# Chunk stride of the ffn operand, and eight matmuls between its second and third unit

## The diff under test

The ffn phase reads its operand through `xc_hi` and `xc_lo`, views of the first 2048 elements of the same two tensors with chunks of 256 elements (1024 bytes), and the steps behind mix write it there. The other phases that use `xg_hi` and `xg_lo` keep 1152 bytes. Between unit 1 and unit 2 of ffn stand eight matmuls with unit 2's `w_hi`, on the same memory read with 1152 bytes between chunks; they write a bank that nothing reads until it is overwritten.

```diff
+        xc_hi, xc_lo = (t[:].rearrange("p c n -> p (c n)")[:, 0:DC * SEQ].rearrange("p (c n) -> p c n", c=DC) for t in (xg_hi, xg_lo))
...
-            first_two("ffn", xg_hi, xg_lo, SEQ, (xg_lo_done, 32), lambda: stats((acc_done, 44), acc))
+            first_two("ffn", xc_hi, xc_lo, SEQ, (xg_lo_done, 32), lambda: stats((acc_done, 44), acc))
+            high_ready("ffn", 0, 2)
+            for k in range(DC):
+                pe.matmul(banks[7][:, 0:SEQ], w_hi[:, (U0["ffn"] + 2) % HL, k * P:(k + 1) * P], xg_hi[:, k, 0:SEQ],
+                          start=k == 0, stop=k == DC - 1, skip_group_check=True)
             for j in range(2, 8):
-                whole("ffn", 0, j, xg_hi, xg_lo, SEQ)
+                whole("ffn", 0, j, xc_hi, xc_lo, SEQ)
             with pe.Fori(1, 5) as i:
                 for j in range(8):
-                    whole("ffn", i, j, xg_hi, xg_lo, SEQ)
+                    whole("ffn", i, j, xc_hi, xc_lo, SEQ)
             for j in range(4):
-                whole("ffn", 5, j, xg_hi, xg_lo, SEQ)
+                whole("ffn", 5, j, xc_hi, xc_lo, SEQ)
...
-                    act.activation(chunk(xg_hi, m), chunk(x, m), ACT.Copy, scale=gains(m)).then_inc(xg_hi_done, 1)
+                    act.activation(chunk(xc_hi if name == "mix" else xg_hi, m), chunk(x, m), ACT.Copy, scale=gains(m)).then_inc(xg_hi_done, 1)
...
-                    src = xg_hi[:, one(m), 0:SEQ].rearrange("p a n -> p (a n)")
-                    dst = xg_lo[:, one(m), 0:SEQ].rearrange("p a n -> p (a n)")
+                    src, dst = (chunk(t, m) for t in ((xc_hi, xc_lo) if name == "mix" else (xg_hi, xg_lo)))
```

## The program it belongs to

```python
h = rmsnorm_2(x, norm2_g[l])
x = x + (jax.nn.silu(h @ ffn_w1[l]) * (h @ ffn_w3[l])) @ ffn_w2[l]
return rmsnorm_2(x, norm_f_g)
```

## The kernel as it stood

| | |
|---|---|
| three runs, us | 1027.44, 1027.24, 1024.03 (median 1027.24) |
| profiled execution, us | 1026.5 |
| its span, us | 1024.6 |
| granted TensorE clock, mean | 0.985 |
| PE busy, us (share of the span) | 989.0 (97%) |
| DVE busy | 776.7 (76%) |
| ACT busy | 545.1 (53%) |
| share of PE in the chain that ended last | 88% |
| DMA, mean over the span | 217 GB/s |

### Profiler output for the unedited kernel

How to read it: one execution, slowest core, us unless ns; L and a number is a source line. 1 busy time by engine, 2 the same in 40 slices (tenths; PEclk the granted TensorE clock), 3 DMA queues, 4 the chain that set the end, 5 groups by cost and what they waited for, 6 DMA issues and landing times.

```text
span 1024.6 us, 19866 instructions
## 1 busy us (share of the span) xinstructions
PE 989.0 (97%) x7850; PEld 938.0 (92%) x7850; DVE 776.7 (76%) x1381; ACT 545.1 (53%) x897; POOL 1.9 (0%) x14
## 2 busy tenths in 40 slices
PE   4799999999999999999999999999999999999996
PEld 1479999999989899999999989898889999999996
DVE  4757976888767777668766889899987887777554
ACT  4248675444655568875544535468116565444343
POOL 0000000000000000000000000000000000000000
PEclk9689999999999999999999999999999999999998
DMA  9997797887464865554655336363445555555631
GB/s 378 421 420 308 280 372 306 310 329 274 132 204 114 304 247 179 192 170 160 213 202 200 125 127 243 112 223 122 162 162 196 178 178 200 198 177 192 205 125 42
DMA packets 35881, 222.29 MB, mean 217 GB/s; under 512 B 3883, under 2 KB 9180, under 8 KB 9436
## 3 DMA queue, kind: packets, MB, share of 16 engines
q1 hardware_dynamic: 35804, 221.22, 59.9%
HBM read 220.13 MB, written 1.07 MB: 216 GB/s over the span
## 4 chain that ended last, share of the span: by engine, by line
PE 88%; DVE 4%; ACT 3%; DMA 3%; issue 1%; SPq 0%; DVEq 0%; ACTq 0%
PE bank L595 23%; PE bank L601 22%; PE bank L596 22%; PE bank L927 11%; PE bank L976 3%; PE s_banks L624 2%; DMA mod_raw<-w_mod 1%; DVE w_lo L1408 1%; ACT w_hi L1047 1%; PE s_banks L976 1%; DMA raw<-weights 1%; DVE mod_raw L1459 1%; ACT ub L1148 1%; PE s_banks L595 0%; PE s_banks L596 0%
## 5 line engine op out<-in xcount | busy, mean ns | idle before, releaser
L1408 DVE TENSOR_TENSOR w_lo<-raw,w_hi 128x1024 fp32r<-128x1024 f32 x268 | 324.9, 1218 | 32.3 <-ACT w_hi L1047 29.9
L1047 ACT ACTIVATE w_hi<-raw 128x1024 fp32r<-128x1024 f32 x268 | 280.0, 1051 | 109.4 <-PE bank L601 103.1
L595 PE MATMUL bank<-xg_hi,w_hi 128*128 128x258 f32 (+1 forms) x1248 | 310.8, 286 | 1.3 <-DVE w_lo L1408 0.8
L596 PE MATMUL bank<-xg_lo,w_hi 128*128 128x258 f32 (+1 forms) x1248 | 306.2, 282 | 0.0
L595 PEld LDWEIGHTS bank<-xg_hi,w_hi 128*128 128x128 f32 x1248 | 236.1, 189 | 6.2 <-issue 5.1
L596 PEld LDWEIGHTS bank<-xg_lo,w_hi 128*128 128x128 f32 x1248 | 236.5, 190 | 0.2
L601 PE MATMUL bank<-xg_hi,w_lo 128*128 128x258 f32 (+1 forms) x1248 | 181.2, 283 | 0.3 <-DVE w_lo L1408 0.3
L601 PEld LDWEIGHTS bank<-xg_hi,w_lo 128*128 128x128 f32 x1248 | 162.9, 190 | 0.8 <-DVE w_lo L1408 0.8
L595 PE MATMUL bank<-hid_hi,w_hi 128*128 128x256 f32 x512 | 123.5, 279 | 0.0
L596 PE MATMUL bank<-hid_lo,w_hi 128*128 128x256 f32 x512 | 123.4, 279 | 0.0
L1811 DVE SCALAR_TENSOR_TENSOR y<-u,vec,y 128x256 f32<-128x256 f32 x240 | 98.5, 480 | 0.2
(11 more groups left out here) (238 smaller groups left out, 1259.5 us busy)
## 6 DMA issues: line engine op xcount, KB each, us to landing
raw<-weights SPq DMA_DIRECT2D x157, 1024.0 KB, 5.0
mod_raw<-w_mod SPq DMA_DIRECT2D x28, 1024.0 KB, 11.5
mod_raw<-w_dots SPq DMA_DIRECT2D x20, 1024.0 KB, 8.6
toep<-bias_by_distance SPq DMA_DIRECT2D x8, 256.0 KB, 5.4
x<-x_in SPq DMA_DIRECT2D x1, 1024.0 KB, 5.0
toep<-bias_by_distance SPq DMA_DIRECT2D x8, 128.0 KB, 3.9
y_out<-yout SPq DMA_DIRECT2D x4, 256.0 KB, 2.5
c_all<-c_row SPq DMA_DIRECT2D x1, 512.0 KB, 14.6
```

What stands on the lines that cost most here:

```text
L595: pe.matmul(dst, hi, r_hi, start=start, stop=False, skip_group_check=True)
L596: pe.matmul(dst, hi, r_lo, start=False, stop=False, skip_group_check=True)
L1047: act.activation(pool_w_hi[:, at, :] if name == "pool" and at < 2 else w_hi[:, at % HL, :], raw[:, slot, (at % 2) * UT * P:(at % 2 + 1) * ...
L1408: ve.tensor_tensor(lo, raw[:, slot, (at % 2) * UT * P:(at % 2 + 1) * UT * P], hi.bitcast(F32), ALU.subtract).then_inc(lo_done, 1)
```

## Expected

TensorE was taken to bound the stretch: eight matmuls add 0.94 us, units 0 and 1 save 0.2 us, the other 42 units and w2 stay, net +0.7 us; forecast 1027.5 us, range 1022.0 to 1029.5.

## On the chip

The edit hardly moved the run time (+0.16%).

The changed kernel takes 1028.47 us (median of 20 runs, 1027.14 to 1030.30), the kernel before 1027.34 us (20 runs, 1024.03 to 1029.36). The ratio is 1.0016, 95% interval 1.0008 to 1.0023: 0.8 to 2.4 us slower, within half a per cent. The ratio is formed from the single runs and isn't the quotient of the two medians, which is 1.0011.

What follows compares the result with a forecast made beforehand.

Steps and rivals of the forecast that it cites:

- TensorE bounds the stretch: In ffn units follow without a gap, so only the pace and number of TensorE's matmuls can move the end.
- Eight matmuls cost 0.94 us: Between units 1 and 2 of ffn, the eight added matmuls take 0.1175 us each, 0.94 us in all.
- Units 0 and 1 save 0.2 us: The first two ffn units follow mix and may save 0.10 us each, 0.2 us together.
- The other 42 units stay at about 2.82 us: The ffn units behind the eight matmuls save nothing from the new distance, staying at about 2.82 us each.
- matmuls at 1152 bytes leave the slow pace behind them: Of two stable paces at 1024 bytes, the eight 1152-byte matmuls pass on the slow one to ffn from unit 2.
- A stop lets the phase fall into the quick pace: A TensorE stop, as at w2's start, allows the quick pace at 1024 bytes; none follows the eight in ffn.
- w2 keeps its wait and its pace: The phase w2 behind ffn was to be unchanged, with its short wait at the start and its quick pace.
- The strongest way to the other side: ffn falls into the quick pace despite the eight, as mix does behind conv: 1023.7 us; no separate chance given.

## Review

### Why the prediction was right in time and direction, and where its mechanism missed

The prediction had the change cost a little: eight more matmuls for 0.94 us, a saving of 0.2 us in the first two units of ffn (the phase in which the change acts, 44 units of 24 matmuls), none in the other 42, no change that counts, 1027.5 us. Its own sum, 1027.2 + 0.7, gives 1027.9 us. Measured were 1028.47 us against 1027.34, a ratio of 1.0016 (1.0008 to 1.0023). Time and direction came right; that the 42 units would save nothing came right by luck, as the reason given for it doesn't hold.

The main cause of the outcome is that the change pays for eight matmuls and gets no quicker units in return. The eight take 0.94 us in the changed kernel's trace, and with them alone, the chunks left at 1152 bytes, the ratio is 1.0016 (1.0004 to 1.0028), the same as that of the whole change. The 42 units behind them take 2.826 us each with chunks 1024 bytes apart and 2.820 us with 1152, and the new distance alone gives a ratio of 1.0007 (0.9997 to 1.0016). These intervals are 1.5 us wide and more, so a share of w2, the phase behind ffn, may be in the time too; it is taken up below.

Point by point:

- *TensorE bounds the stretch, so only pace and number of matmuls count.* Right: TensorE is busy in 125.64 of the 125.64 us of ffn and in 62.15 of the 62.15 us of w2, and the granted clock is 1.00 there in both kernels.
- *Eight matmuls cost 0.94 us.* Right: 0.94 us in the timeline, and 125.47 - 124.53 = 0.94 us when they alone were added.
- *Units 0 and 1 save 0.2 us, at the pace of mix, the phase ahead of ffn (2.72 us a unit, 113.3 ns a matmul).* Mis-sized. From the first matmul of ffn to the end of unit 1 the trace shows 6.01 us (830.32 to 836.33) against 6.09 (829.92 to 836.01): 0.08 us. Their matmuls on the high weights, which read the high and low operand in turn, start every 116 to 117 ns, and those behind the norm's sum every 118 ns.
- *The other 42 units stay at about 2.82 us.* Right in size, 2.826 us.
- *Because matmuls at 1152 bytes leave the slow pace behind them.* This step failed. With the eight left out the units are just as slow (ffn 124.71 us, against 124.53 before the change), and in the changed kernel itself the matmuls between the norm's sum (a matmul that stands between the first six and the last two chunks of units 0 and 1) and the eight start every 118 ns already. The trace of the kernel before spoke against the step too, and the prediction named this as its way to the other side: there mix follows matmuls at 1152 bytes without a gap, and its first 64 matmuls, to 815.42 us, take 7.28 us, 113.8 ns each:

```profile
807.20 1.11 PE L601 MATMUL bank<-xg_hi,w_lo 128*128 128x256 f32 x8
808.14 0.28 PE L595 MATMUL bank<-act_hi,w_hi 128*128 128x256 f32 x1
...
815.42 1.07 PE L601 MATMUL bank<-act_hi,w_lo 128*128 128x256 f32 x8
```

What holds of the step is narrower: with eight matmuls at 1024 bytes in the same place the units ran at 2.77 us and ffn was 2.24 us shorter than in the changed kernel, in the one trace of it. No run left the norm's sum out, so whether it is what ends the quicker pace of units 0 and 1 isn't shown.

- *A stop lets the phase fall into the quick pace.* This failed as well. With a stop of 0.45 us behind the eight the units stayed at 2.82 us, and in w2 the same short stop as in the kernel before left the slow pace.
- *w2 keeps its wait and its pace.* Failed in the trace: the wait is there, but w2 takes 62.15 us instead of 59.84. This is the largest single difference between the two traces, 2.31 us, and the prediction held it to be nothing.
- *The strongest way to the other side, 1023.7 us with ffn at the pace of mix.* It didn't come. The quickest ffn of any trace had 2.77 us a unit, not 2.72.

What stays open: by the traces ffn and w2 together cost 1.11 + 2.31 = 3.42 us, while the timed runs put the whole at 0.8 to 2.4 us. Two things lie between. w2 behind 1152 bytes is sometimes slow as well (one trace of seven), so its 2.31 us don't count in full in a median. And the start of ffn lies between 826.9 and 831.2 us over eleven traces, 4.3 us apart, more than the whole difference. w2 was slow in all four traces with the new distance, one of each of four kernels; why, and how much of it is in the measured time, no run tells. What makes a phase with chunks 1024 bytes apart run at one pace or another stays open too.

### What to carry to other kernels

When one phase of a kernel is quicker than another for the same matmuls, the layout that it has and the other lacks is a guess at the cause, and a third phase that has the layout and is slow, as down0 was here (2.83 us a unit), says that the layout is not enough: try the layout by itself before anything is added to it. Look behind the place of the change as well, since a phase that the diff doesn't touch can change its pace and weigh more than the phase that was changed. Where single executions spread over 5 us and the stages behind a point, at one pace of their matmuls, repeat to 0.02 us, take the effect of a change in those stages from the lengths of the stages, and say beside it what the timed runs bear out.

### What the runs showed of the hardware that was not expected

Matmuls of 256 columns, each with its own 128x128 weights, run at one of a few steady spacings at the same granted clock of 1.00, and keep it for hundreds of matmuls: 528 matmuls of w2 in 59.84 us or in 62.14 us, that is 113.5 or 117.9 ns from start to start (over 527 gaps), in two executions of one kernel, so with the same code, operands and chunk distance. In w2 the spacing is set right behind the short stop at its start: that stop was followed by the quick spacing in six traces and by the slow one in five.

The Trainium skill, page "TensorE: Matmul & The Clock Gate", section "Back-to-back issue gap", gives the isolated gap of a warm matmul (at 2.4 GHz, the upper level of the clock) as about N / 2.4 + 2.5 ns, and adds that in a stream of weight loads and matmuls both set the spacing. An estimate worked out from that formula for 256 columns is 109.2 ns; both spacings of this case lie above it, by some 4 and 9 ns.

With chunks 1024 bytes apart ffn has a third spacing: 116 to 117 ns where high and low operand alternate and 113 to 114 ns where the high one is read alone, 2.77 us a unit. It lasted for all 42 units in the one kernel whose eight matmuls were at 1024 bytes; in the changed kernel it was gone behind the norm's sum, in the middle of the phase's first two units.
